# Scale columns first in the front of a hybrid layer, scan parameters issued by GpSimd

**Profile.** How to read it: one execution, slowest core, us unless ns; L and a number is a source line. 1 busy time by engine, 2 the same in 40 slices (tenths; PEclk the granted TensorE clock), 3 DMA queues, 4 the chain that set the end, 5 groups by cost and what they waited for, 6 DMA issues and landing times. The chain is left out here.

```text
span 1460.4 us, 23246 instructions
## 1 busy us (share of the span) xinstructions
PE 1268.3 (87%) x6894; PEld 963.1 (66%) x6894; DVE 1069.1 (73%) x1980; ACT 753.6 (52%) x1609; POOL 616.1 (42%) x735
## 2 busy tenths in 40 slices
PE   5999999969898999699999998169999999999820
PEld 1688888855565656478888887048888888886300
DVE  3788878737786778557777764799999999993026
ACT  2432223213455758534444443148898899894134
POOL 1107767842232881012333221135665666564115
PEclk9999999987999989999999999579999999999975
DMA  9523444468987645324444453855989888879999
GB/s 328 154 83 127 160 159 173 151 217 315 310 283 208 183 159 162 129 100 144 144 144 146 166 163 131 310 189 144 279 250 273 242 221 260 247 184 301 374 294 356
DMA packets 111574, 305.35 MB, mean 209 GB/s; under 512 B 22884, under 2 KB 47589, under 8 KB 103758
## 3 DMA queue, kind: packets, MB, share of 16 engines
q1 hardware_dynamic: 85110, 230.90, 45.0%
q0 software_dynamic: 19360, 55.88, 16.3%
q10 hardware_dynamic: 7024, 17.60, 3.4%
HBM read 307.81 MB, written 97.21 MB: 277 GB/s over the span
## 5 line engine op out<-in xcount | busy, mean ns | idle before, releaser
L2943 DVE TENSOR_TENSOR ex_w_lo<-route_wgu,ex_w_hi 128x1024 fp32r<-128x1024 f32 x152 | 178.9, 1219 | 3.2 <-issue 2.4
L2671 POOL DMA_INDIRECT scratch_acc<-route_o,ex_to x43 | 83.6, 1944 | 186.6 <-DMA scratch_acc<-route_o,ex_to 108.5
L2712 ACT ACTIVATE ex_w_hi<-route_wgu 128x1024 fp32r (+1 forms) x152 | 152.8, 1065 | 6.0 <-issue 3.2
L147 PE MATMUL fr_ps_m<-fr_whi,fr_hl 128*128 128x512 f32 (+1 forms) x384 | 138.8, 362 | 1.0 <-DVE fr_wlo L657 0.5
L149 PE MATMUL fr_ps_m<-fr_whi,fr_hl 128*128 128x512 f32 (+1 forms) x384 | 136.1, 355 | 0.0
L148 PE MATMUL fr_ps_m<-fr_wlo,fr_hl 128*128 128x512 f32 (+1 forms) x384 | 136.0, 354 | 0.0
L2036 POOL TENSOR_SCALAR mx_st<-mx_st 128x1 f32<-128x1 f32 x68 | 38.7, 569 | 228.3 <-ACT mx_j L2084 128.1
L147 PE MATMUL ex_ps_h<-ex_w_hi,ex_xT 128*128 128x512 f32 x304 | 122.5, 403 | 0.2
L148 PE MATMUL ex_ps_h<-ex_w_lo,ex_xT 128*128 128x512 f32 x304 | 119.0, 391 | 0.0
L147 PE MATMUL mx_ps_m<-mw_area,mx_hT 128*128 128x512 f32 x272 | 108.9, 401 | 4.1 <-issue 2.1
L148 PE MATMUL mx_ps_m<-mw_area,mx_hT 128*128 128x512 f32 x272 | 107.3, 395 | 0.0
(11 more groups left out here) (549 smaller groups left out, 3482.1 us busy)
## 6 DMA issues: line engine op xcount, KB each, us to landing
route_wd<-in_w_exp_down_dram SPq DMA_DIRECT2D x47, 1024.0 KB, 12.9
route_wgu<-in_w_exp_gate_dram SPq DMA_DIRECT2D x46, 1024.0 KB, 10.8
route_wgu<-in_w_exp_up_dram SPq DMA_DIRECT2D x46, 1024.0 KB, 13.6
scratch_rec<-fr_w SPq DMA_DIRECT2D x16, 1048.0 KB, 4.1
s_rec<-scratch_rec SPq DMA_DIRECT2D x32, 524.0 KB, 5.9
scratch_proj<-fr_io SPq DMA_DIRECT2D x16, 640.0 KB, 3.0
scratch_acc<-in_zeros_dram SPq DMA_DIRECT2D x18, 512.0 KB, 5.6
fr_w<-in_w_ada_dram SPq DMA_DIRECT2D x8, 1024.0 KB, 9.1
```

Of the source, the lines that this page charges most:

```text
L147: nc.tensor.matmul(out, hi, w_hi, start=first, stop=False)
L2671: pool.indirect_dma_start(T["acc"], bass.IndirectOffsetOnAxis(to[:, t:t + 1], 0), o[:, t % 2, :], None, compute_op=ALU.add).then_inc(sem(" ...
L2712: A(w_hi[:, par, c * PW:(c + 1) * PW], wgu[:, bass.ds(slot * (KD * 2 * DE) + c * PW, PW)], ACT.Copy).then_inc(S["w_rounded"], 1)
L2943: vec.tensor_tensor(w_lo[:, par, c * PW:(c + 1) * PW], wgu[:, bass.ds(slot * (KD * 2 * DE) + c * PW, PW)], w_hi[:, par, c * PW:(c + 1) * P ...
```

**Starting point.**

| | before |
|---|---|
| median of 3 runs | 1457.71 us |
| profiled execution | 1462.23 us |
| its span in the trace | 1460.4 us |
| TensorE busy | 1268.3 us (87%) |
| VectorE busy | 1069.1 us (73%) |
| ScalarE busy | 753.6 us (52%) |
| GpSimd busy | 616.1 us (42%) |
| DMA, mean over the span | 209 GB/s |
| mean granted TensorE clock | 0.938 |

**Task.**

```
mod = (silu(c) @ w_ada + b_ada)                 # c: 1 prompt row, 8 sample rows; w_ada 1024 x 6144
sh1, sc1, gt1, sh2, sc2, gt2 = split(mod, 6)
hn   = rms_norm(x, g_pre_mix) * (1 + sc1) + sh1 # x_prompt 2048 x 1024, x_sample 8 x 8 x 1024
proj = hn @ w_in                                # w_in 1024 x 1280
u, q, k, v = split(proj, ...)
# scan over u, 32 groups of 16 channels and 64 states
lbar = exp(lam * exp(log_dt));  bbar = (lbar - 1) / lam * b;  cmat = c_re + i c_im
# attention, gate, norms, output projection and the experts follow
```

**Patch.** The loads of w_ada are divided: the 8 scale units (columns 1024 to 2047) come first, then w_in, then the 8 shift units (columns 0 to 1023). The scan's parameters are loaded by GpSimd's queue instead of SyncE's, and are flipped on TensorE after the fourth partial product, not after the second modulation unit. Their copies and the angles on VectorE stand behind the remainders of w_in. The shift's part of the modulation, the shift rows and the sample tile's flip stand within tile 1's product; its sample products after it. The bias is added to tiles 0 and 1 in tile 2's step, and the turns of levels 0, 1 and 2 stand ahead of it and of `inputs`. Buffers are shared in another way: w_in's first two blocks have a tile of their own (`late`), which later holds `NB`, `kq`, `Bm` and `Bb`, and the sample projection has a buffer of its own. The stage after the front waits for one store fewer.

```diff
@@ SyncE
-            unit(0)
-            unit(1)
-            ... (sgn, lam, log_dt, d, c, state: 15 loads, params)
-            for u in range(2, 4):
-                unit(u)
+            for u in range(6):
+                scale_unit(u)
             sp.wait_ge(cT_done, 1)
             sp.dma_start(x[:, 0, :], xp[:, 0, :]).then_inc(x_in[0], 16)
+            for u in range(6, KD):
+                scale_unit(u)
+            for k in range(4):
+                rows_in(k)
             sp.dma_start(x[0:NS, 1, :], xs).then_inc(x_in[1], 16)
-            for u in range(4, 8):
-                unit(u)
-            for k in range(KD):
-                ... (w_in)
+            for k in range(4, KD):
+                rows_in(k)
+            for u in range(KD):
+                shift_unit(u)
@@ GpSimd: after b_ada and g_pre_mix
+            ... (c, state, sgn, lam, log_dt, d: the same 15 loads, params)
-            pool.wait_ge(w_in[KD - 1], 16)
+            pool.wait_ge(s_mm, EARLY_MM)
             ... (loads of b: Bm)
-            pool.wait_ge(e_ready, 1)
+            pool.wait_ge(powers_ready, TURNS)
+            pool.wait_ge(s_out, BIAS_IN)
+            pool.wait_ge(small_out, 16)
@@ ScalarE
             square(0)
-            square(1)
-            ... (two Sin of the angles)
-            root(0)
-            root(1)
             move(0)
             act.wait_ge(prepared, GAINS)
-            for k in range(5):
-                split(k)
-            move_s()
+            split(0)
+            split(1)
+            root(0)
+            split(2)
+            split(3)
+            square(1)
+            split(4)
+            root(1)
             for k in range(5, KD):
                 split(k)
             square(2)
+            root(2)
+            move(1)
             out(0)
-            move(1)
-            root(2)
+            turn_rates()
+            move_s()
+            out(1)
             square(3)
+            root(3)
+            move(2)
             out_s()
-            root(3)
-            for t in range(1, NPT):
+            square(4)
+            root(4)
+            for t in range(2, NPT):
@@ TensorE
-            for u in range(2):
-                unit(u)
-            ... (flips of the parameters)
-            for u in range(2, 5):
-                unit(u)
+            for u in range(6):
+                scale_unit(u)
             flip(0)
-            for u in range(5, 8):
-                unit(u)
+            for u in range(6, KD):
+                scale_unit(u)
             ... (flip of the gains; gain rows; before: shift rows as well)
             for k in range(4):
                 first_product(k)
-            flip_s()
+            flip_params()
+            first_product(4)
+            first_product(5)
+            shift_unit(0)
+            shift_unit(1)
+            first_product(6)
+            flip(1)
+            first_product(7)
+            for u in range(2, 5):
+                shift_unit(u)
+            product(1)
+            for k in range(4):
+                sample_product(k)
+            flip(2)
             for k in range(4, KD):
-                first_product(k)
-                sample_product(k - 4)
-            sample_product(4)
-            flip(1)
-            for k in range(5, KD):
                 sample_product(k)
-            for t in range(1, NPT):
+            for t in range(2, NPT):
@@ TensorE, within product(t)
+                        if t == 1 and c == 2 and k == 6:
+                            flip_s()
                     if t == 1 and c == 0:
+                        for u in range(5, KD):
+                            shift_unit(u)
+                    elif t == 1 and c == 1:
+                        shift_rows()
+                    elif t == 2 and c == 0:
                         ... (bias rows)
@@ VectorE
-            angles()
-            mean(0)
-            mean(1)
-            invert(0)
-            invert(1)
-            move(0)
-            fold()
-            gains()
-            for k in range(3):
-                low(k)
-            scale_s()
-            low(3)
-            shift_s()
-            for k in range(4, KD):
-                low(k)
-            mean(2)
-            magnitudes()
+            picks()
+            move(0)
+            fold_scale()
+            gains()
+            low(0)
+            mean(0)
+            low(1)
+            low(2)
+            invert(0)
+            low(3)
+            mean(1)
+            low(4)
+            invert(1)
+            scale_s()
+            for k in range(5, KD):
+                low(k)
+            take_params()
+            mean(2)
+            invert(2)
+            move(1)
+            angles()
+            fold_shift()
+            magnitudes()
+            shift_s()
             powers()
+            mean(3)
+            invert(3)
             power_tables()
-            move(1)
-            invert(2)
-            mean(3)
+            move(2)
+            turns((0, 1, 2))
+            mean(4)
             inputs()
-            invert(3)
-            for t in range(1, NPT):
+            invert(4)
+            for t in range(2, NPT):
                 if t + 1 < NPT:
                     move(t + 1)
-                if t == 1:
-                    turns((0, 1, 2))
+                if t == 2:
+                    add_bias(0)
                 add_bias(t - 1)
```

More of the change, by code:

```diff
@@ L201, in front @@
         w = s.sb("w", [P, 8192])
-        w_bufs = w[:, :].rearrange("p (b n) -> p b n", b=4)
         rec = w[:, 0:6 * RECW].rearrange("p (b g w) -> p b g w", b=3, g=2)
         E = s.sb("E", [P, 3 * 1024])
-        raw = [io[:, 0, :], io[:, 1, :], E[:, 0:INW], E[:, INW:2 * INW]] + [w_bufs[:, n, 0:INW] for n in range(4)]
+        late = s.sb("late", [P, 3072])
+        raw = [late[:, 0:INW], late[:, INW:2 * INW], E[:, 0:INW], E[:, INW:2 * INW]] + [w[:, n * INW:(n + 1) * INW] for n in range(4)]
+        samp = raw[KD - 1]
+        scales = [w[:, u * D:(u + 1) * D] for u in range(KD)]
+        spare = [scales[n] for n in range(5, KD)]
+        shifts = [io[:, 0, 0:D], io[:, 1, 0:D]] + spare + spare
         t3, t4 = w[:, 6 * RECW:6 * RECW + 512], w[:, 6 * RECW + 512:6 * RECW + 1024]
@@ L221, in front @@
         modB, gain = t1, t2
-        NB, kq = s.sb("NB", [P, 2, 2, L, GC]), s.sb("kq", [GC, 2, 2, P])
+        NB = late[:, 0:512].rearrange("p (b g t c) -> p b g t c", b=2, g=2, t=L)
+        kq = late[0:GC, 512:1024].rearrange("p (b g n) -> p b g n", b=2, g=2)
         sgn = s.sb("sgn", [P, 1])
@@ L225, in front @@
         vi = s.sb("vi", [P, 2, NG], I32)
-        Bm, Cm, Bb = s.sb("Bm", [P, 2, NG, GC]), s.sb("Cm", [P, 2, NG, GC]), s.sb("Bb", [P, 2, NG, GC])
+        Bm, Bb = (late[:, a:a + 1024].rearrange("p (r g c) -> p r g c", r=2, g=NG) for a in (1024, 2048))
+        Cm = s.sb("Cm", [P, 2, NG, GC])
         pw = s.sb("pw", [P, 2, L + 1, NG])
@@ L235, in front @@
         mod_bank = ps_x[:, 0, :]
[L236 to L240, removed]
+        (c_loaded, cleared, consts, c_ready, cT_done, cT_ready, mod_mm, mod_done, params, bc_in) = (
+            s.sem(n) for n in ("c_loaded", "cleared", "consts", "c_ready", "cT_done", "cT_ready", "mod_mm", "mod_done", "params", "bc_in"))
+        prepared, mods_mm, sT_ready, s_mm, s_out = (s.sem(n) for n in ("prepared", "mods_mm", "sT_ready", "s_mm", "s_out"))
+        (GAINS, TAKEN, REDUCED), (GAINS_FLIPPED, GAIN_ROWS, PARAMS_FLIPPED, SHIFT_ROWS) = (1, 2, 3), (1, 2, 3, 4)
+        (EARLY_MM, SAMPLE_MM, BIAS_MM), (SAMPLE_OUT, BIAS_IN), (SINGLES, TURNS) = (1, 2, 3), (3, 6), (1, 2)
+        unit_in = [s.sem(f"unit{n}") for n in range(KD)]
         w_in = [s.sem(f"w_in{n}") for n in range(KD)]
@@ L247, in front @@
         mm_done, out_a, out_v = s.sem("mm_done"), s.sem("out_a"), s.sem("out_v")
-        reduced, sins, step, pstep, e_ready, singles = (s.sem(n) for n in ("reduced", "sins", "step", "pstep", "e_ready", "singles"))
+        sins, step, pstep, powers_ready = (s.sem(n) for n in ("sins", "step", "pstep", "powers_ready"))
         tt_zero, mats, n_out, kq_mm, kq_a, kq_v, tab_v, tab_p, small_out = (
@@ L278, in _, with scale_unit, shift_unit, rows_in @@
         def _(sp):
[L279 to L282, removed]
+            def scale_unit(u):
+                sp.dma_start(scales[u], T["w_ada"][0, u * P:(u + 1) * P, D:2 * D]).then_inc(unit_in[u], 16)
+            def shift_unit(u):
+                if u >= 5:
+                    sp.wait_ge(mod_mm, KD + u - 2)
+                elif u >= 2:
+                    sp.wait_ge(mod_mm, KD)
+                sp.dma_start(shifts[u], T["w_ada"][0, u * P:(u + 1) * P, 0:D]).then_inc(unit_in[u], 16)
+            def rows_in(k):
+                if k >= 4:
+                    sp.wait_ge(mod_mm, 5)
+                sp.dma_start(raw[k], T["w_in"][0, k * P:(k + 1) * P, :]).then_inc(w_in[k], 16)
             def store(t):
@@ L348, in _ @@
             store(NPT - 1)
-            sp.wait_ge(stored[0], 8 * 16)
+            sp.wait_ge(stored[0], 7 * 16)
```

(110 more changed lines are left out.)

65 lines of the change are left out of this document (25 added, 40 removed).

**Estimate beforehand.** Arriving weights bound the kernel ahead of the first projection product; a first remainder 15 us earlier gave gains of 4.5 us on VectorE's path and 14 on TensorE's, taken as 8 us: 1450 us, 8 in 10 between 1444 and 1457.

**Outcome.** New time over old: 1.0057, so slower.

The change makes the kernel slower: the median went from 1457.71 us (7 runs, 1451.47 to 1463.52) to 1466.81 us (7 runs, 1463.19 to 1474.87). The ratio is 1.0057, with a 95% interval of 1.0037 to 1.0077, that is 5 to 11 us. The predicted gain of 8 us did not come.

What follows compares the result with a forecast made beforehand.

Steps and rivals of the forecast that it cites:

- Half of the modulation's columns first: Ahead of the first projection product: loading only the scale half first takes 4 MB off that path, 10.6 us.
- The parameter loads on GpSimd's queue, and a lighter queue: Ahead of the first remainder: moved parameter loads and the lighter queue before the third unit give an estimated 4 to 5 us.
- the 15 us that the prediction had in all: First weight remainder on VectorE: should start near 23 us instead of 38.17 us, 15 us earlier.
- VectorE's path to the first table chunk: Gains about 15 - 10.5 = 4.5 us, with 10.5 us of copies and angles behind the remainders; several us to spare.
- TensorE's own path: Front on TensorE: 15 us earlier start, plus 7 for ScalarE's stall, minus 8 for added work, gains 14 us.
- ScalarE's wait of 7.10 us for VectorE: At 91.31 us, ahead of the second tile's eviction: with the turns moved up, this 7.10 us stall should go.
- The rival: At the parameter flips: parameters behind GpSimd's other loads hold TensorE's queue by 20 us, about 1465 us; slower: chance 0.12.

**Why the prediction was wrong.**

The prediction took 8 us off; 9.1 us were added. The main cause is that VectorE delivers the first chunk of the scan's tables 10.39 us later (at 128.95 us instead of 118.56). TensorE, which before found it ready 3.07 us early, now stands still for 4.94 us and restarts at a lower clock. With part of VectorE's turns left out in the changed kernel, so that the chunk came 5.6 us earlier, the wait was gone and the kernel took 1459.67 us, level with the kernel before (ratio 1.0011, 0.9988 to 1.0035). With 6.6 us of TensorE's products left out instead, it took 1464.48 us: the chunk came only 0.84 us earlier, and TensorE spent the freed time in waits for VectorE and ScalarE. The same cut on VectorE in the kernel before, in one execution, moved nothing (tables at 121.74 us instead of 121.63): there VectorE did not come last.

Two steps of the prediction failed. The one on VectorE's path made the kernel slower; the one on TensorE's path had already used up the gain, since with VectorE's wait gone the changed kernel was level and not 8 us faster. Point by point, each step first and then what was measured:

- **Half of the modulation's columns first takes 10.6 us off the way to the first remainder: agrees in size.** The first remainder (VectorE's first work on w_in) starts at 27.64 us instead of 38.17, 10.5 us earlier, and TensorE's first product 10.4 us earlier. No run had this move without the one of the parameter loads, so its own share is not shown.
- **The parameter loads on GpSimd's queue, and a lighter queue, give 4 to 5 us more: wrong.** On that queue they still took DMA time from the scale units. With them held back until those had landed, the first remainder started at 22.47 us, 15.7 us earlier than before and near the 15 us that the prediction had in all. Yet the last remainder then ended only 1 us earlier, and tile 4's first eviction (ScalarE takes the first columns of its product) came 2.3 us later, so this term was not what decided the end.
- **VectorE's path to the first table chunk gains 15 - 10.5 = 4.5 us, with several us to spare: the step that made the kernel slower.** It lost 10.39 us, and the spare time was 3.07 us. The sum moved the 10.5 us of copies and angles behind the remainders and took the rest of the list as running on without a stop. But the list now stops at points that TensorE and ScalarE set: for the flip (transpose) of tile 1 (3.82 us), the shift's products (4.07), the shift rows (3.22), tile 3's mean (1.40 and 1.29) and the flip of tile 2 behind four sample products (2.51), 16.3 us between 45 and 84 us. From 40 to 80 us VectorE is busy 23.71 us; before it was 33.59. Up to 40 us it had done as much as before (14.8 us after, 14.5 before): the earlier remainders only replaced the copies and angles that had run there free of charge while the weights came in. Up to the first table chunk it is busy 82.57 us after and 83.03 before, so the loss is idle time and not more work.
- **What was moved behind those waits is what the table needs.** In the kernel before, `inputs` (9 us) stood ahead of tile 2's move (VectorE's step on the flipped tile as it leaves PSUM), at 70.5 to 79.4 us; now it stands at 93.6 to 102.4 us, behind that move and the turns, since the loads of b wait for sample products. The move itself is 3.65 us late (83.20 us instead of 79.55); the other 6.74 us are `inputs`, less some 2 us of waits that the kernel before had here. With `inputs` and the powers moved ahead and those loads made earlier, the same amount of work delivered the chunk 3.85 us earlier and tile 4's first eviction came 3.75 us earlier. The time of that kernel (1467.24 us, ratio 1.0043, 1.0014 to 1.0071) does not tell it from the changed one. The rest of the 10.39 us was not recovered in a run, and whether another order can recover it stays open.
- **TensorE's own path gains 15 + 7 - 8 = 14 us: wrong by 16 us.** It lost 2.33 us (tile 5's flip at 123.09 us instead of 120.76). The added work was 11.1 us, not 7 to 8: parameter flips 1.8, the eight shift units 7.45, the shift rows 1.88. With a wait of 1.27 us ahead of the parameter flips and about 0.5 us more of others, that eats up the head start of 10.44 us: -10.4 + 11.1 + 1.3 + 0.5 = 2.5, measured 2.33. The 7 us of ScalarE's stall should not have been added: TensorE was 19.67 us busy from 80 to 100 us before, so the stall cost it next to nothing.
- **ScalarE's wait of 7.10 us for VectorE goes: wrong.** It became 6.04 us and, at the next two tiles, 10.69 and 9.68 us. VectorE's small steps for the next tile's norm stand behind `inputs` and the bias of two tiles, then behind the long turns, then behind the table chunk.
- **The rival, slower because the parameters arrive late at their flips and hold TensorE (1465 us): not what happened.** TensorE waited 1.27 us there, and for VectorE (the sample tile's scaling), not for a load. That its 1465 us lies near the measured time is chance.

The loss at tile 4's first eviction adds up: 2.33 us of TensorE's own, 5.11 us more at the wait for the table (it takes 4.94), 1.55 us by the lower clock, 8.99 us in all. The medians differ by 9.1 us; over the five changed kernels that were run several times, the time rose with the lateness at tile 4.

**What to carry to other kernels.**

Work that an engine did while it waited for the first loads cost nothing here, and moved behind them it had to be paid for: the first products came 10.4 us earlier, and 11.1 us of TensorE's work and VectorE's 10.5 us of copies and angles landed behind them, so that TensorE came out 2.33 us late. Before an early stage is pulled forward, write down for every engine what its list does in the freed time and which event of another engine each entry waits for, since in an ordered list the entry that waits stops all behind it. Then follow the path of the operand that the busiest engine waits for through the new order, idle times included; a sum of busy times alone gave the wrong sign here.

**What the runs showed of the hardware.**

**Loads on two engines' queues are not free of each other.** With the 15 parameter loads issued by GpSimd while SyncE's queue brought the scale columns, the first weight remainder started at 27.64 us; with them held back until the columns had landed, at 22.47 us. Over the first 45 us the rate was 321 GB/s in both kernels: the loads only changed places. The Trainium skill says the same in "DMA: Bandwidth & Descriptors", section "Issuing engines are not separate DMA queues": transfers from all issuing engines run on the same 16 DMA engines and interleave. The trace agrees, with these 5.17 us.

**A wait can cost TensorE twice.** After the idle 4.94 us the granted clock was 0.91 in the stretch from 125 to 130 us and 0.74 from 130 to 135 us, a mixture of its two levels, 1.2 and 2.4 GHz; the matmul of 512 columns took 0.63 us where it takes 0.39, and the way from the first table to the next eviction grew by 1.55 us. Not each wait did this: with sample products left out, TensorE waited 2.30 us at the same place, and the granted clock was 1.00 from 125 to 135 us. With the parameter loads held back, TensorE was busy for 2.76 and 2.83 of 5 us in two stretches and was granted 0.80 and then 0.50, the lower level throughout. The Trainium skill, "TensorE: Matmul & The Clock Gate", section "What's actually happening", calls the throttled state the default, which activity releases; the trace agrees, with a granted clock of 0.74 from 130 to 135 us and 1.00 from 135 to 140 us, where TensorE worked on without a wait.

**VectorE slows down beside GpSimd.** The same two operations of a table chunk, 128x256 with both inputs in SBUF, took 0.80 and 0.94 us for the first chunk, while GpSimd worked on its own chunk from 120.64 us on, and 0.41 us each for a later chunk, after GpSimd's last operation had ended at about 134.9 us (VectorE's timeline after):

```profile
122.61 0.80 DVE L944 TENSOR_TENSOR fr_t<-fr_late,fr_PR 128x256 f32<-128x256 f32 x1
123.34 0.94 DVE L945 TENSOR_TENSOR fr_t<-fr_late,fr_QR 128x256 f32<-128x256 f32 x1
...
137.53 0.41 DVE L944 TENSOR_TENSOR fr_t<-fr_late,fr_PR 128x256 f32<-128x256 f32 x1
137.87 0.41 DVE L945 TENSOR_TENSOR fr_t<-fr_late,fr_QR 128x256 f32<-128x256 f32 x1
```

The Trainium skill states in "SBUF — State Buffer", section "Who interferes with whom", that a VectorE instruction with two inputs in SBUF contends with a GpSimd instruction that reads SBUF. The trace agrees, with a factor of about two. The rows show the two at the same time; no run took GpSimd's work away. It is no cause of the loss: the kernel before shows the same slow first chunk (0.80 and 0.96 us). It does mean that VectorE's path to the first chunk is longer than a sum by the fast rows would say.
